# Sums of squares in an mLSTM mixer moved from GpSimd to ScalarE, VectorE and TensorE

## What was changed

The squares of the 8 unit norms go from GpSimd to ScalarE and their sums to VectorE. The norms of tiles 1 and 2 (the second and third) take their squares from ScalarE, and TensorE adds all 8 of them in bank 6 by 8 accumulating matmuls; GpSimd's sums fall away. Tile 0's norm stays on GpSimd. The output projection of the last unit takes bank 7 in place of bank 6.

```diff
                     if kc == 0:
-                        TT(uacc[:, 0:n], xin, xin, ALU.mult, xk, ["uacc"], eng="pool")
+                        ACT(uacc[:, 0:n], xin, AF.Square, xk, ["uacc"])
                         return
-                    TT(usq[b2][:, 0:n], xin, xin, ALU.mult, xk, ["usq%d" % b2], eng="pool")
+                    ACT(usq[b2][:, 0:n], xin, AF.Square, xk, ["usq%d" % b2])
                     o, ok = (uacc, "uacc") if kc < KC - 1 else (usq[b2], "usq%d" % b2)
-                    TT(o[:, 0:n], uacc[:, 0:n], usq[b2][:, 0:n], ALU.add, ["uacc", "usq%d" % b2], [ok], eng="pool")
+                    TT(o[:, 0:n], uacc[:, 0:n], usq[b2][:, 0:n], ALU.add, ["uacc", "usq%d" % b2], [ok])
...
-                bk = fbank() if U < NU - 1 else 4 + gi % 3
+                bk = fbank() if U < NU - 1 else (4, 5, 7)[gi % 3]
...
-            tail = final and k == 4
+            tail = final and k == 4 or nx["pe"]
...
-                    if nx["act"]:
+                    if nx["act"] or tail:
                         ACT(o[:, 0:n], xin, AF.Square, xk, [ok])
                     else:
                         TT(o[:, 0:n], xin, xin, ALU.mult, xk, [ok], eng="pool")
                     if tail:
                         MM(banks[nx["bank"]()][:, 0:n], invd_bf[:], o[:, 0:n], kc == 0, kc == KC - 1, [ok, "invd"], ["B%d" % nx["bank"]()])
...
         def norm_early(k, keys):
+            nx["pe"] = k > 0
             pre, fin, held[k] = norm_tile(k, V_G + 8, keys)
+            nx["pe"] = False
             bgq.extend(pre + [fin])
```

More of the change, by code:

```diff
@@ L956, in norm_tile @@
                     pre.append(lambda kc=kc: scale(kc))
-                post = post[0:4] + [out(0, 4)] + post[4:6] + [out(4, 6)] + post[6:8] + [out(6, 8)] if tail else post + [out(0, 8)]
+                post = post[0:4] + [out(0, 4)] + post[4:6] + [out(4, 6)] + post[6:8] + [out(6, 8)] if k == 4 else post + [out(0, 8)]
             elif k > 0:
```

## What the kernel has to compute

```python
def rmsnorm(x, g):
    y = x * lax.rsqrt(jnp.mean(x * x, axis=-1, keepdims=True) + EPS) * g
    return y

for i in range(2):                                  # mixers: mLSTM, short conv
    x = x + mixers[i](rmsnorm(x, mix_norms[i]), *mix_params[i])
    x = x + conv_ffn(rmsnorm(x, ffn_norms[i]), *ffn_params[i])
return rmsnorm(x, final_norm)

# mLSTM, per chunk and head (4 heads), carry C, n:
num = einsum('ts,sv->tv', sk, v) + sc * (q @ C)
h = num / max(abs(den), exp(-m));  h = h * rsqrt(mean(h*h) + EPS) * head_norm * o_gate
```

## The kernel as it stood

| | |
|---|---|
| time, median of 3 | 1611.42 us (1610.6 to 1720.55) |
| the profiled execution | 1609.34 us, span of its slowest core 1607.8 us |
| spans of the 8 cores | 1605.6 to 1607.8 us, granted clock 0.992 to 0.994 |
| TensorE matmul (PE) | 1534.8 us busy, 95% of the span |
| VectorE (DVE) | 1208.9 us, 75% |
| ScalarE (ACT) | 788.9 us, 49% |
| GpSimd (POOL) | 504.4 us, 31% |
| chain that ended last | PE 87%, DVE 5%, issue 3%, ACT 2%, DMA 2%, POOL 1% |

### Its profile

How to read it: one execution, slowest core, us unless ns; L and a number is a source line. 1 busy time by engine, 2 the same in 40 slices (tenths; PEclk the granted TensorE clock), 3 DMA queues, 4 the chain that set the end, 5 groups by cost and what they waited for, 6 DMA issues and landing times.

```text
span 1607.8 us, 29980 instructions; the slowest of 8 cores (1605.6 to 1607.8 us)
## 1 busy us (share of the span) xinstructions
PE 1534.8 (95%) x9947; PEld 918.0 (57%) x9947; DVE 1208.9 (75%) x2232; ACT 788.9 (49%) x1561; POOL 504.4 (31%) x567
## 2 busy tenths in 40 slices
PE   4998999999799999999999999999999999999995
PEld 2656777777455555555555555555555555555552
DVE  2627777766898778787789765588987788887887
ACT  2525656554754435344376422345543444444675
POOL 3224343502722222222254300123421222322465
PEclk9999999999999999999999999999999999999998
DMA  9980000005340700700600340520510510700125
GB/s 168 179 179 15 2 2 2 2 1 77 53 70 1 119 1 1 117 3 1 88 18 1 39 67 1 77 43 1 80 20 1 80 20 1 118 1 1 42 43 126
DMA packets 52264, 74.81 MB, mean 47 GB/s; under 512 B 2064, under 2 KB 40336, under 8 KB 52112
## 3 DMA queue, kind: packets, MB, share of 16 engines
q0 software_dynamic: 38272, 55.66, 23.5%
q1 hardware_dynamic: 13840, 17.23, 4.5%
HBM read 120.16 MB, written 8.39 MB: 80 GB/s over the span
## 4 chain that ended last, share of the span: by engine, by line
PE 87%; DVE 5%; issue 3%; ACT 2%; DMA 2%; POOL 1%; DVEq 0%; ACTq 0%; POOLq 0%
PE B L335 86%; DVE CX L365 2%; ACT SC L351 2%; DMA X<-xp 2%; PE B L339 1%; DVE SC L365 1%; DVE X L365 1%; DVE SC L355 1%; ACT L351 0%; DVE X L355 0%; DVE RA L355 0%; POOL SC L355 0%; POOL RA L372 0%; ACT RA L351 0%; POOL X L355 0%
## 5 line engine op out<-in xcount | busy, mean ns | idle before, releaser
L335 PE MATMUL B<-CX,RA 128*128 128x413 bf16 (+3 forms) x5760 | 993.3, 325 | 26.7 <-DVE SC L365 15.6
L335 PEld LDWEIGHTS B<-CX,RA 128*128 128x128 bf16 x5760 | 559.4, 98 | 408.4 <-issue 42.1
L365 DVE SCALAR_TENSOR_TENSOR SC<-B,vecs,SC 128x411 f32<-128x411 f32 (+1 forms) x880 | 550.8, 642 | 75.1 <-ACT SC L351 37.4
L355 POOL TENSOR_TENSOR SC<-SC 128x411 bf16<-128x411 bf16 (+7 forms) x353 | 341.3, 970 | 685.5 <-ACT SC L351 364.4
L351 ACT ACTIVATE SC<-B,vecs 128x411 f32<-128x411 f32 (+2 forms) x448 | 308.4, 692 | 426.4 <-PE B L335 422.8
L335 PE MATMUL B<-SC,RA 128*128 128x411 bf16 (+3 forms) x2372 | 426.2, 327 | 3.5 <-DVE X L355 1.3
L355 DVE TENSOR_TENSOR X<-X,B 128x411 f32<-128x411 f32 (+3 forms) x436 | 249.9, 581 | 102.9 <-PE B L335 99.9
L335 PEld LDWEIGHTS B<-SC,RA 128*128 128x128 bf16 x2372 | 229.5, 98 | 166.5 <-issue 4.8
L351 ACT ACTIVATE SC<-SC 128x411 bf16<-128x411 f32 (+9 forms) x502 | 204.7, 422 | 57.8 <-DVE SC L365 42.8
L351 ACT ACTIVATE SC<-B 128x413 f32<-128x413 f32 (+9 forms) x140 | 73.3, 524 | 169.1 <-PE B L335 158.2
L365 DVE SCALAR_TENSOR_TENSOR CX<-X,vecs,SC 128x411 bf16<-128x411 f32 (+4 forms) x184 | 136.6, 772 | 9.4 <-ACT SC L351 8.6
(11 more groups left out here) (67 smaller groups left out, 688.4 us busy)
## 6 DMA issues: line engine op xcount, KB each, us to landing
RA<-l_w_up POOLq DMA_DIRECT2D x10, 1536.0 KB, 19.9
RA<-l_w_down POOLq DMA_DIRECT2D x5, 1536.0 KB, 32.1
X<-xm SPq DMA_DIRECT2D x7, 1024.0 KB, 14.7
RA<-l_w_in POOLq DMA_DIRECT2D x7, 1024.0 KB, 17.5
RA<-l_w_up POOLq DMA_DIRECT2D x4, 1280.0 KB, 17.4
y<-X SPq DMA_DIRECT2D x3, 1644.0 KB, 10.2
X<-xp POOLq DMA_DIRECT2D x8, 512.0 KB, 31.2
RA<-l_w_in POOLq DMA_DIRECT2D x2, 2048.0 KB, 70.2
```

The costliest lines, as they stand in the source:

```text
L335: P.add("pe", lambda e: e.matmul(out, lhsT=lhsT, rhs=rhs, start=start, stop=stop), reads, writes, cost=cost or max(0.026, free(out) / 2400.0))
L355: P.add(eng, lambda e: e.tensor_tensor(out=out, in0=in0, in1=in1, op=op), reads, writes, cost=cost)
L365: P.add("dve", lambda e: e.scalar_tensor_tensor(out=out, in0=in0, scalar=scalar, in1=in1, op0=op0, op1=op1), reads, writes, cost=0.16 + 0. ...
```

## Expected

The prediction took TensorE to bound the kernel where the change acts. Gains of 5 and 2 us at the mixer's end, 2 in the first chunks and 2 in the body, less 2.4, gave -8.6 us: 1603 us, range 1592 to 1614.

## Timing with the edit

Change in run time: -0.31%.

The changed kernel takes 1606.24 us, the median of 9 executions, against 1611.42 us for the kernel before. The ratio of the two is 0.9969, with a 95% interval of 0.9958 to 0.9980: faster by 0.31%, or 5.0 us (3.2 to 6.8 us). The ratio leaves out executions in which half of the chip ran at a lower clock. The profiled execution took 1606.38 us; its cores span 1599.6 to 1604.8 us. Core 5, which the rows of before come from, spans 1600.6 us; the lines of after are from core 5 too, unless core 0 (1604.8 us) is named.

A forecast was written before the change was run, and what follows sets the result against it.

The forecast's parts named there:

- TensorE bounds the mixer: Mixer: TensorE busy 243.58 of 250 us in the body, so only 6.4 us can be won there.
- 2 were forecast: Mixer's body: 2 us of TensorE's idle time to be won.
- VectorE's apply would fall from 753 ns to about 400: Apply on 256 columns, slowed while GpSimd works: about 0.4 us without it, 56 of them giving back about 19 us.
- The moved sums: Sums moved from GpSimd to VectorE: 49 at an estimated 0.45 us, 22 us, so VectorE's load hardly changes.
- the squares on ScalarE: About 56 squares moved to ScalarE at 0.42 us, 24 us; it has room, 145 of 250 us busy.
- 2 us to be won in the first chunks: Mixer's first chunks, where TensorE idles 5.4 of 40 us: 2 us to be won.
- 5 of the 8.1 idle us at the mixer's end to be won: Mixer's end: VectorE's last chain no longer shares its time with the third tile's norm on GpSimd; 5 us won.
- 2 more by the clock: Mixer's end, where TensorE's granted clock is 0.83: 2 us more to be won by the clock.
- 2.4 for 14 more matmuls: Cost on TensorE: 14 more matmuls of 411 columns at about 0.17 us each, 2.4 us.
- The way to a slower kernel: Squares and sums queue ahead of the recurrence's small operations; seven later units wait 3 to 5 us more, about 1635 us; slower: 0.03.

## Review

### Why the prediction was right, and which term was mis-sized

The prediction said 1603 us, 8 less than before, within 2%, and its range of 1592 to 1614 holds the 1606.24 us measured. The range holds the unchanged kernel too, so the points below say more than it does.

**The main cause.** The kernel is 5 us faster because GpSimd's norm work, on which TensorE's waits in the mixer did not end, no longer slows VectorE, on which many of them did. With the change in place and as many squares and sums put on GpSimd again, into a strip that nobody reads, and every instruction of TensorE, VectorE and ScalarE in the same order, the kernel took 1614.24 us: the load alone costs 8.1 us, more than the whole gain. With 15 such instructions in the last chunk alone it took 1610.93 us, as much as before the change. The rival, that shorter chains and the new order of the lists did it and GpSimd's work was harmless, said 1606 for both and is out. That the new order gains something besides is not ruled out: in the first run the load gave back 2.1 of the 6.2 us won behind unit 0, and in the second 2.5 of the 8.8 won at the mixer's end. But the new lists also lose, 4.8 us ahead of unit 0 and part of the 7.9 behind the mixer, and no run has GpSimd's work gone with the old lists kept.

**Point by point.**

- *TensorE bounds the mixer, so only its idle time can be won.* Right. In the 250 us of the mixer's body it went from 243.58 to 245.17 us busy, and the stretch between the first and the sixteenth chunk's transposes is 2.0 us shorter; 2 were forecast.
- *VectorE's apply would fall from 753 ns to about 400, and give back 19 us.* Right in kind: it fell to 503, which gives back 14 us over 56 of them; the operations on 4 columns fell from 241 to 161 ns, which had not been counted. The moved sums were to take 0.45 us each and take 426 ns; the squares on ScalarE 0.42 us and take 416 ns. VectorE's load between the first and the sixteenth chunk fell by 3.9 us (177.87 to 173.98), so that it hardly changed, as was said, and ScalarE had the room.
- *2 us to be won in the first chunks.* Near, as the sum of two parts that were not foreseen. The projections and the first chunk behind unit 0 became 6.2 us shorter. But ahead of it, between the end of the first stage and unit 0's first projection, 4.8 us were lost (7.49 to 12.29 us): GpSimd, idle, had taken unit 0's squares when its columns landed, at 61 us; ScalarE runs its list in order and has them behind the evictions of the first stage, at 97 us. TensorE waits 2.94 us for the last sum, and on core 0 its granted clock falls to 0.66 in those 10 us, that is, part of them at 1.2 GHz. With unit 0's norm alone put back on GpSimd the kernel took 1600.36 us, 6.1 less than the change as made, and that stretch 7.49 us again.
- *5 of the 8.1 idle us at the mixer's end to be won, and 2 more by the clock, less 2.4 for 14 more matmuls.* This is the term that was mis-sized. The stretch between the last two chunks' transposes did shrink, from 24.88 to 16.09 us, more than forecast: on core 5 TensorE's idle time there fell from 7.10 to 1.16 us, and its busy time from 18.07 to 14.93 with a granted clock of 1.00 in place of 0.87. But what comes behind it took 7.9 us longer, so that about 0.9 us is left of the 4.6 forecast. The sum counted time won there as time won at the end of the kernel. Behind the last chunk, in the first ConvFFN's first steps, both engines were nearly full before the change (VectorE 49.78 and TensorE 48.77 of 52.51 us). VectorE still had the same applies and convolutions to do, 5.5 us more of them behind the last chunk, and TensorE waited for it there, 6.25 us in place of 3.74. And 16 of the ConvFFN's first matmuls, about 2.8 us, which had run in the last chunk before, moved behind it, with 12 more of the norms' matmuls in their place. These two make 5.3 of the 6.7 us by which that stretch of core 5 grew; the rest is not traced.
- *The way to a slower kernel: squares and sums ahead of the recurrence's small operations, 3 to 5 us in each of seven units.* It did not come about in the body. The one place where an in-order list did hold the kernel up was unit 0.

Taken together: 4.8 lost, 6.2, 2.0 and 8.8 won, 7.9 given back, 4.3 us net by the marks of the profiled execution, against 5.0 us (3.2 to 6.8) timed. The sum of the prediction had 8.6; the end of the mixer makes 3.7 us of the difference, and the first chunks 0.6.

What stays open: how much of the 6.2 us behind unit 0 is the faster VectorE (its applies there fell from 824 to 485 ns, 2.7 us over 8 of them), how much the new order. With the unread work on GpSimd these applies took 862 ns again and the stretch grew by 2.1 us; but that work doesn't lie just where the old one lay. And taking two more tiles' sums off GpSimd in the ConvFFN cut TensorE's waits from 6.25 to 1.84 us but gave it 3.9 us more work; its time of 1604.40 us (ratio 0.9961, interval 0.9918 to 1.0004) makes a small gain likely and doesn't show it.

### What to carry to other kernels

Work on GpSimd that nothing waits for is not free where VectorE is on the path: compare the mean time of the same VectorE group beside GpSimd's work and without it (753 and 503 ns here), and look for the groups with all tensor inputs in SBUF. Before idle time of the bounding engine is counted as a gain, read which engines are busy in the stretch behind it, and what work had filled the gaps: here VectorE was 95% and TensorE 93% busy there, and of 8.8 us won the stretches behind gave 7.9 back. When work moves from an engine that is idle to one that runs a full list in order, look at its first instance, whose data are there long before its place in the list comes; moving that one back was worth 6.1 us, more than the change itself.

### What the runs showed of the hardware that was not expected

- The smallest VectorE operations suffer the most in proportion: on 4 columns 0.83 to 0.92 us beside GpSimd's tensor operations, 0.16 to 0.17 us alone. What was added didn't grow with the width: 0.67 to 0.75 us there, and 0.36 to 0.78 on applies of 411 columns (1.01 to 1.43 us against 0.65). In the chain of five 4-column operations on which the last chunk's outputs wait, three were slowed.
- Not all operations were slowed. The state update on 256 columns, with one input in PSUM, took 472 ns in the mean with GpSimd's norms in the mixer, and 475 without them; the reciprocal on 4 columns, with one input, took 0.18 us beside the unread work in the last chunk and 0.18 without it.
- Pauses of 2.9 and 1.0 us on TensorE were followed by a granted clock of 0.66 over 10 us on core 0, and 15 matmuls of 512 columns took 5.70 us where 16 had taken 3.61. Core 1 paused 2.9 and 0.6 us and kept its clock at 1.00. So the same wait cost 3.1 us there and 4.8 in the median of the cores.
